# A hybrid Fourier and retention layer on eight cores: gate products between the first head's projections, decay tables behind the first group, Fourier copies shared with ACT

**Trace summary.** One profiled execution on the slowest core, in us unless ns is written; L12 is line 12 of the kernel. 1 busy time (PEld: TensorE's weight loads), 2 busy tenths in 40 slices (PEclk: granted clock), 3 DMA queues, 4 the chain that ended last, 5 costly groups with the idle time before them and its releaser, 6 DMA issues.

```text
span 830.9 us, 13668 instructions; the slowest of 8 cores (821.6 to 830.9 us)
## 1 busy us (share of the span) xinstructions
PE 635.9 (77%) x4272; PEld 364.6 (44%) x4272; DVE 413.4 (50%) x937; ACT 401.9 (48%) x767; POOL 106.1 (13%) x301
## 2 busy tenths in 40 slices
PE   0046755888979876879988898878888768699994
PEld 0033533555545533534444454645545435344442
DVE  0233343475765652521455566676656534313576
ACT  0547542466273651255476756373745511652432
POOL 4000002121212111000012122212121110000000
PEclk9999667999999997989999999999899978999998
DMA  8998007709996008160069987003000071600493
GB/s 125 225 253 223 1 2 95 109 3 172 156 158 98 2 1 123 42 164 2 4 160 216 200 133 100 2 2 102 1 1 2 0 117 43 134 14 1 148 330 156
DMA packets 31315, 79.38 MB, mean 96 GB/s; under 512 B 3846, under 2 KB 14598, under 8 KB 31116
## 3 DMA queue, kind: packets, MB, share of 16 engines
q0 software_dynamic: 15248, 28.88, 23.1%
q1 hardware_dynamic: 15996, 49.62, 22.6%
HBM read 77.99 MB, written 25.17 MB: 124 GB/s over the span
## 4 chain that ended last, share of the span: by engine, by line
PE 53%; ACT 14%; DVE 14%; issue 11%; DMA 6%; SPq 1%; DVEq 1%; ACTq 0%; POOL 0%; POOLq 0%
ACT R L877 13%; PE ps L636 12%; PE ps L706 10%; PE ps L522 7%; PE ps L620 6%; DVE R L1070 5%; DVE R L1062 5%; DMA R<-x 4%; PE ps L643 3%; PE ps L576 2%; DVE R L1066 2%; PE ps L663 2%; PE ps L566 2%; DMA R<-w_in 1%; DVE R L1067 1%
## 5 line engine op out<-in xcount | busy, mean ns | idle before, releaser
L877 ACT ACTIVATE R<-ps 128x384 bf16<-128x384 f32 (+6 forms) x348 | 207.6, 625 | 357.6 <-PE ps L636 108.5
L636 PE MATMUL ps<-R 128*128 128x384 bf16 x1024 | 196.0, 342 | 4.6 <-ACT R L877 4.5
L1062 DVE TENSOR_TENSOR R<-R 128x1024 bf16<-128x1024 bf16 (+4 forms) x212 | 111.8, 566 | 53.4 <-ACT R L877 45.0
L636 PEld LDWEIGHTS ps<-R 128*128 128x128 bf16 x1024 | 100.4, 102 | 67.2 <-issue 17.2
L706 PE MATMUL ps<-R 128*128 128x512 bf16 x512 | 113.3, 379 | 0.0
L486 POOL CAST R<-R 128x128 bf16<-128x128 f32 x240 | 70.4, 293 | 329.8 <-DVE R L1070 329.8
L1070 DVE SCALAR_TENSOR_TENSOR R<-R,ps 128x128 f32<-128x128 f32 x240 | 83.1, 346 | 44.6 <-DVE R L1070 27.1
L877 ACT ACTIVATE R<-R 128x512 bf16<-128x512 bf16 (+7 forms) x164 | 96.5, 625 | 8.4 <-DMA R<-x 4.0
L1062 DVE TENSOR_TENSOR R<-ps,R 128x512 bf16<-128x512 f32 (+2 forms) x82 | 50.7, 634 | 94.3 <-PE ps L551 66.9
L706 PEld LDWEIGHTS ps<-R 128*128 128x128 bf16 x512 | 49.3, 98 | 57.4 <-issue 0.9
L620 PE MATMUL ps<-R 128*128 128x512 bf16 x256 | 71.0, 428 | 0.0
(11 more groups left out here) (70 smaller groups left out, 543.8 us busy)
## 6 DMA issues: line engine op xcount, KB each, us to landing
R<-x SPq DMA_DIRECT2D x48, 512.0 KB, 6.7
out<-R POOLq DMA_DIRECT2D x16, 512.0 KB, 8.2
out<-R SPq DMA_DIRECT2D x16, 512.0 KB, 4.3
R<-w_in POOLq DMA_DIRECT2D x6, 1024.0 KB, 18.4
R<-w_ada POOLq DMA_DIRECT2D x8, 512.0 KB, 20.3
R<-w_out POOLq DMA_DIRECT2D x2, 2048.0 KB, 17.6
R<-R SPq DMA_DIRECT2D x64, 64.0 KB
R<-ctx SPq DMA_DIRECT2D x4, 512.0 KB, 11.6
```

The lines of the kernel that those rows point to most:

```text
L636: ins = e.matmul(ps[t % 2][:, 0:384], M.hT[:, ic, t * 128:(t + 1) * 128], W(ic, 1024 + h * 512, 1408 + h * 512), start=ic == 0, stop=ic == 7)
L877: return e.activation(out=out, in_=in_, func=func, **kw)
L1062: return e.tensor_tensor(out=out, in0=in0, in1=in1, op=op)
```

**Timings so far.**

| | us |
|---|---|
| median of 3 runs (832.03 to 836.05) | 834.33 |
| the profiled execution, its own time | 832.57 |
| its span on the slowest core (core 3; the cores span 821.6 to 830.9) | 830.9 |
| PE busy | 635.9 (77%) |
| DVE busy | 413.4 (50%) |
| ACT busy | 401.9 (48%) |
| POOL busy | 106.1 (13%) |

**Reference program.**

```python
h_c = modulate(rms_norm(ctx, g_pre), shift_c, scale_c)          # 256 context tokens
st_fwd, st_bwd = final retention states of k, v = h_c @ w_in    # both directions

h = modulate(rms_norm(x, g_pre), shift, scale)                  # 2048 tokens, width 1024
f_in, f_gate, q, k, v, r_gate = split(h @ w_in)                 # 512 columns each
q, k = axial_rotary(q) * QK_SCALE, axial_rotary(k)
ret = bidirectional_retention(q, k, v, decay_logit, st_fwd, st_bwd)   # 4 heads, chunks of 128
y = concat([fourier_branch(f_in, f_gate, w_fourier),
            group_norm(ret) * gn_gain * silu(r_gate)]) @ w_out
out = x + gate * rms_norm(y, g_post)

shift, scale, gate = split(silu(c) @ w_ada + b_ada)
fourier_branch: real(fft2 over tokens and 128 channels) @ w_fourier * silu(f_gate)
decay tables: exp(log_gamma * distance), per head and direction
```

**Modification.**

1. **Small loads.** SP issues only `cT` first, then the first four token tiles, then the other seven small loads, then the rest.
2. **Tables.** The decay tables become a part `TAB` on ACT and DVE, placed after the first four units' square sums and transposes and ahead of `ADA`. `silu(c)` waits for `cT` alone. Four tiles move in SBUF so that nothing overlaps.
3. **The norm's parts written out.** `NORM_FIRST` and `NORM` list every `SQ`, `RS`, `SCL`, `XT` and `EV`. The first projection comes ahead of `XT(4)`; a group's transposes stand one or two slots behind their scalings.
4. **Head 0.** Slots hold four `P`, one `RG`, four `P`, one `RG`, and so on (`HEAD0`), with its own table `EARLY0`.
5. **Loads of weights.** POOL issues head 1's weights after `xn0` 13 and the gate columns and head 2's weights after `xn0` 15, ahead of all casts.
6. **Context of head 0.** `CP`, `CV`, `S0` of head 0 use the ring's banks instead of banks 5, 6, 7.
7. **The drain.** For `r < U_ON_ACT = 9` ACT makes the copy `U(r)`, for both samples; DVE keeps `r = 9` to 15.

```diff
@@ sp_program
-    for out, in_ in ((M.cT, M.cT_d), (M.pn, M.cd["c_pn"]), (M.idx, M.cd["c_idx"]),
-                     (M.dl, M.dl_d.partition_broadcast(128)), (M.bT, M.bT_d),
-                     (M.gpre, M.gpre_d), (M.gn, M.gn_d), (M.qn, M.cd["c_qn"])):
-        dma(out=out, in_=in_).then_inc(s.up("small", s.total.get("small", 0), by=16), 16)
+    dma(out=M.cT, in_=M.cT_d).then_inc(s.up("cT", by=16), 16)
     for u in range(20):
         g, t = u // 4, u % 4
+        if u == 4:
+            for out, in_ in ((M.bT, M.bT_d), (M.gpre, M.gpre_d), (M.pn, M.cd["c_pn"]), (M.idx, M.cd["c_idx"]),
+                             (M.dl, M.dl_d.partition_broadcast(128)), (M.gn, M.gn_d), (M.qn, M.cd["c_qn"])):
+                dma(out=out, in_=in_).then_inc(s.up("small", s.total.get("small", 0), by=16), 16)
@@ pool_program
+    q.wait_ge(("xn0", 13))
+    load_head(0, 1)
+    q.wait_ge(("xn0", 15))
+    dma(out=M.WADG, in_=wada_v[:, :, 2048:3072]).then_inc(s.up("wadg", by=16), 16)
+    load_head(0, 2)
     def loads(b, h, sd, p):
-        if b == 0 and (h, sd, p) == (0, 0, 1):
-            load_head(0, 1)
-
-            q.wait_ge(("xn0", 15))
-            dma(out=M.WADG, in_=wada_v[:, :, 2048:3072]).then_inc(s.up("wadg", by=16), 16)
-            load_head(0, 2)
@@ tables of the order
-FIRST = {8: [("CP",), ("CK",), ("CV",)], 9: [("S0",)]}
+HEAD0 = [("P", 0), ("P", 1), ("P", 2), ("P", 3), ("RG", 0), ("P", 4), ("P", 5), ("P", 6), ("P", 7), ("RG", 1),
+         ("P", 8), ("P", 9), ("P", 10), ("P", 11), ("RG", 2), ("P", 12), ("P", 13), ("P", 14), ("P", 15), ("RG", 3)]
+NORM_FIRST = [("SQ", 0), ("SQ", 1), ("RS", 0), ("SCL", 0), ("SCL", 1), ("SQ", 2), ("SQ", 3), ("RS", 1), ("XT", 0),
+              ("XT", 1), ("SCL", 2), ("SCL", 3), ("XT", 2), ("XT", 3), ("TAB",), ("SQ", 4), ("SQ", 5), ("ADA",),
+              ("EV", 0), ("RS", 2), ("SCL", 4), ("SCL", 5)]
+NORM = {0: [("SQ", 6), ("XT", 4), ("XT", 5)], 1: [("SQ", 7), ("RS", 3), ("SCL", 6), ("SCL", 7)],
+        2: [("SQ", 8), ("XT", 6), ("XT", 7), ("EV", 1)], 3: [("SQ", 9), ("RS", 4)], 4: [("SCL", 8), ("SCL", 9)],
...
+        13: [("CP", 0), ("CK", 0), ("CV", 0), ("SQ", 18), ("SQ", 19), ("RS", 9), ("XT", 16), ("XT", 17), ("SCL", 18),
+             ("SCL", 19)], 14: [("S0", 0), ("XT", 18), ("XT", 19), ("EV", 4)]}
+EARLY0 = {5: [("R", 0)], 7: [("X", 0)], 9: [("QD", 0)], 10: [("R", 1)], 12: [("X", 1)], 13: [("QD", 1)],
+          15: [("R", 2), ("KV", 0, 0)], 16: [("ST", 0, 0), ("KV", 0, 1)], 17: [("X", 2), ("ST", 0, 1)],
+          18: [("QD", 2), ("R", 3), ("KV", 0, 2), ("SC", 0)], 19: [("PT", 0), ("X", 3), ("ST", 0, 2), ("SC", 1), ("PT", 1)]}
-NORM = {0: (8,), 1: (9,), 2: (10,), 3: (11,), 4: (12,), 5: (13,), 6: (14,), 7: (15,), 8: (16,), 9: (17,), 10: (18,),
-        11: (19,)}
@@ act_program, retention
         def F(r):
+            if r < U_ON_ACT:
+                q.wait_ge(("fproj", b, r), ("st1", b, r - 2) if r >= 2 else None)
+                act(M.U[r % 2], ps[r % 2][:, :], ACTF.Copy).then_inc(s.up("U0", b, r), 1)
             if r:
                 q.wait_ge(("st1", b, r - 1))
@@ dve_program, retention
         def F(r):
-            if r < 16:
-                q.wait_ge(("fproj", b, r), ("st1", b, r - 2) if r >= 2 else None)
-                ts(M.U[r % 2], ps[r % 2][:, :], 1.0, None, ALU.mult).then_inc(s.up("U", b, r), 1)
+            if U_ON_ACT <= r < 16:
+                q.wait_ge(("fproj", b, r), ("st1", b, r - 2))
+                ts(M.U[r % 2], ps[r % 2][:, :], 1.0, None, ALU.mult).then_inc(s.up("U1", b, r), 1)
```

More of the change, by code:

```diff
@@ L572, in CP @@
             for bb in range(NB):
-                q.wait_ge(bank.take(6 + bb, "cv", h))
+                k = 6 + bb if h else ring.next()
+                q.wait_ge(bank.take(k, "cv", h))
                 for t in range(2):
                     for ic in range(8):
-                        ins = e.matmul(ps[6 + bb][:, t * 256:(t + 1) * 256],
+                        ins = e.matmul(ps[k][:, t * 256:(t + 1) * 256],
                                        M.hTc[:, ic, bb * 256 + t * 128:bb * 256 + (t + 1) * 128],
@@ L582, in S0 @@
             q.wait_ge(("ck", h), ("cv", h))
-            q.wait_ge(bank.take(5, "S0", h))
+            k = 5 if h else ring.next()
+            q.wait_ge(bank.take(k, "S0", h))
             for bb in range(NB):
@@ L617, in F @@
             if r < 16:
-                q.wait_ge(bank.take(r % 2, "U", b, r))
+                q.wait_ge(bank.take(r % 2, "U%d" % (r >= U_ON_ACT), b, r))
                 for ic in range(8):
@@ L761, in do @@
             parts[name](*args)
[L763 to L781, removed]
     if b == 0:
-        for u in range(8):
-            norm(u)
+        for part in NORM_FIRST:
+            do(*part)
     for n in range(5):
         for i in range(20):
-            if n < 4 and i < 16:
+            if (b, n) == (0, 0):
+                name, k = HEAD0[i]
+                do(name, 0, k)
+            elif n < 4 and i < 16:
                 do("P", n, i)
@@ L797, in retention_order @@
             if n < 4:
-                for part in EARLY.get(i, ()):
+                for part in (EARLY if b or n else EARLY0).get(i, ()):
                     do(part[0], n, *part[1:])
@@ L803, in retention_order @@
             if b == 0 and n == 0:
[L804 to L807, removed]
+                for part in NORM.get(i, ()):
+                    do(*part)
             if b == 0 and (n, i) == (1, 3):
@@ L901, in retention, with TAB @@
     def retention(b):
+        def TAB():
+            q.wait_ge(("small", 96))
+            act(M.e1, M.dl, ACTF.Exp, scale=-1.0).then_inc(s.up("e1"), 1)
+            q.wait_ge(("e1",))
+            act(M.spl, M.e1, ACTF.Ln, bias=1.0).then_inc(s.up("spl"), 1)
+            q.wait_ge(("lg",))
+            act(M.gC, M.lg, ACTF.Exp, scale=128.0)
+            for h in range(4):
+                for sd in range(2):
+                    act(M.tmpQ[:, h, sd, :], M.qn[:, sd * 128:(sd + 1) * 128], ACTF.Exp, scale=M.lg[:, 4 * sd + h:4 * sd + h + 1])
+            for i, (lo, ic) in enumerate([(0, 4), (4, 1), (0, 2), (4, 3), (0, 0), (4, 5)]):
+                ins = act(M.kq[:, 4 * i:4 * i + 4], M.lg[:, lo:lo + 4], ACTF.Exp, scale=M.idx[:, ic:ic + 1])
+            ins.then_inc(s.up("kq"), 1)
+            for h in range(4):
+                q.wait_ge(("tmpD", h))
+                act(M.tmpD[h], M.tmpD[h], ACTF.Exp).then_inc(s.up("expD", h), 1)
         def SQ(u):
@@ L924, in CV @@
             for bb in range(NB):
-                ins = act(M.cv[:, bb, :, :], ps[6 + bb].rearrange("p (t i e) -> p t i e", t=2, i=2)[:, :, 1, :], ACTF.Copy)
+                k = 6 + bb if h else ring.next()
+                ins = act(M.cv[:, bb, :, :], ps[k].rearrange("p (t i e) -> p t i e", t=2, i=2)[:, :, 1, :], ACTF.Copy)
             ins.then_inc(s.up("cv", h), 1)
@@ L1028, in out @@
         out_order(b, OUT=OUT, ORS=ORS, SQ=SQ, RS=RS)
-    q.wait_ge(("small", 112))
+    q.wait_ge(("cT",))
     act(M.siluT, M.cT, ACTF.Silu).then_inc(s.up("siluT"), 1)
[L1033 to L1046, removed]
     for b in range(NB):
@@ L1092, in retention, with TAB @@
     def retention(b):
+        def TAB():
+            q.wait_ge(("spl",))
+            ts(M.lg, M.spl, -1.0, None, ALU.mult).then_inc(s.up("lg"), 1)
+            q.wait_ge(("lg",))
+            for h in range(4):
+                chain(ts(M.tmpD[h], M.pn[:, 0:128], M.lg[:, h:h + 1], None, ALU.mult))
+                stt(M.tmpD[h], M.pn[:, 128:256], M.lg[:, 4 + h:5 + h], M.tmpD[h], ALU.mult, ALU.add).then_inc(
+                    s.up("tmpD", h), 1)
+            q.wait_ge(("kq",))
+            ts(M.QD, M.tmpQ, QK_SCALE, None, ALU.mult)
+            for h in range(4):
+                q.wait_ge(("expD", h))
+                ts(M.DT[:, h, :], M.tmpD[h], QK_SCALE, None, ALU.mult).then_inc(s.up("DT", h), 1)
         def RS(k):
@@ L1130, in CK, with S0 @@
             ins.then_inc(s.up("ck", h), 1)
+        def S0(h):
+            if h == 0:
+                ring.next()
         def GT():
```

33 lines of the change are left out of this document (11 added, 22 removed), and 4 rows, old and new, of the table NORM.

**Estimate beforehand.** Bounds named: DMA at the start, hand-overs in head 0, PE and DVE taking turns in the drains. 832.57 less 16 (head 0) and 17 per drain is 782.6; forecast 784, own range 774 to 790, full range 773 to 803.

**Outcome.** Faster: a run takes 4.6% less time than it did.

| | before | after |
|---|---|---|
| median of 4 runs, us | 833.33 | 795.23 |
| lowest to highest | 832.03 to 836.05 | 794.46 to 815.65 |
| ratio of the times, 95% interval | | 0.9542 (0.9515 to 0.9568) |
| the profiled execution, its own time | 832.57 | 794.46 |
| its span on the slowest core | 830.9 (core 3) | 792.9 (core 7; the cores span 788.1 to 792.9) |

The run of 815.65 was disturbed on the chip and is left out of the ratio. The changed kernel is 38 us faster; 784 were forecast, and 795 lies in the range 773 to 803.

What follows compares the result with a forecast made beforehand.

Steps and rivals of the forecast that it cites:

- The start: Before head 0, bound by DMA: small loads land by 42, and the first projection waits for head 0's weights until 59.1.
- Head 0 up to P(12): Head 0, followed along ACT with four table loads more (5.1 us): P(12) starts about 120.7.
- From P(12) to head 1: End of head 0: PE's remaining work and 2 us for one rotary; head 1 starts at 136, not 152.02, gain 16.
- Head 1's weights: Step to head 1: load issued about 93 instead of 128.68, so PE's idle of 9.06 us goes.
- The drain's waits for DVE: Drain, F(0) to F(9): of 12.0 us of PE's waits for DVE, 2 to 3 us of waits stay.
- term of 17: Drain, F(0) to F(9), each sample: 24.5 us instead of 41.8, a gain of 17, bounds 5.5 and 19.7.
- what is late next: Drain, once PE and DVE stop taking turns: the scan that directly follows its product, 2 to 3 us of waits.
- rival (d): Drain: X(r) waits for the shuffle of X(r-4), copies U stand behind it and PE stops; slower, 838; chance 0.03.
- (a): Drain: waits go but the clock stays low or scans remain the pace; 11 per sample, 795; chance 0.17.
- (b): Head 0: gain 8 instead of 16, ACT fullest and projections waiting for a Silu's bank; 790; chance 0.12.
- (c): Drain does not shorten, because the bank, not DVE's order, holds PE; only 16 to 20 come, 815; chance 0.04.
- (e): Head 0, ACT: each table switch costs twice 1.28 us because the engine empties first; 789; chance 0.02.

Runs made afterwards that it cites:

- Experiment 8: The changed kernel with the seven other small loads ahead of the token tiles again: 793.7 us, ratio 0.9557.
- experiment 9: The kernel of experiment 1 with head 0's small product KV(0, 2) moved behind the transposes X(3): 779.86 us, ratio 0.9391.
- experiment 7: The changed kernel with head 1's weights, the gate columns and head 2's weights issued as late as before: 806.6 us, ratio 0.9714.
- experiment 1: The changed kernel with the w_out load issued only after the drain's copy X(15), for both samples: 783.84 us, ratio 0.9409.
- experiment 6: The changed kernel with head 0's four gates of sample 0 passed through Copy instead of Silu: 788.35 us, ratio 0.9483.

**Why the prediction was right and wrong, by its steps.**

- **The start.** Right: small loads 42.33 (forecast 42), first projection 57.26 (59.1), held by `w_in` for 16.61 us. Experiment 8 confirms that the early tiles bring nothing.
- **Head 0 up to P(12).** Right in sum: 119.75 (120.7), from an account that went instruction by instruction along ACT. P(4) was to start at 75.9 behind the first Silu, and it starts at 74.88 behind it. The four more table loads in this stretch came as counted; the fifth lies in the start, where it costs nothing that can be seen, as the first projection waits for its weights.
- **From P(12) to head 1.** This step failed: 15.3 us were forecast, and it took 20.15. The sum held PE's work and 2 us of waiting for one rotary. The waits were 3.98: 2.69 for the ring's bank that a scan still reads, which the sum did not have (experiment 9 gives 1.8 us back), and 1.29 for a copy of ACT. PE's work was longer too, as it was partly at the low clock behind its waits: the four projections took 7.2 instead of 5.2 to 6.5, with 2.72 for P(12) behind a wait of 3.24, and the small products and transposes 3.6 instead of 2.5, with 1.01 for the eight behind the wait of 2.69 where the same eight took 0.61 at 129.59.
- **Head 1's weights.** Right: no idle for `w_in` at the step to head 1, and without the move 14 us are lost (experiment 7). The sum had credited it with 9.06 and the hand-overs with the rest. In truth all of the 13 us need the move, since nothing else can show while the weights are late.
- **The drain's waits for DVE.** Right: 12.0 became 0.5, and PE's waits for L1080 are 0.3, under the 3 us named. With the load out of the way the stretches are 23.85 and 24.21 against a forecast of 24.5.
- **The drain as it ran.** The term of 17 was mis-sized: 11.9 and 11.2 came. The failed step is "what is late next". The prediction named the scan, and it is the shuffle. Its rival (d) describes what happened: `X(r)` waits for the shuffle of `X(r-4)`, `U` stands behind it, and PE stops. It was priced only as a landing that is slow in all slots, where it happens once per sample and costs 6 to 7 us of the drain's stretch (29.90 and 31.18, against 23.85 and 24.21 in experiment 1). It stood at 0.03, with "nothing in the rows gives a shuffle's landing" for it, and against it that PE's waits in the old drain name DVE, which says nothing of a drain whose shuffles start earlier. But the trace of before held the `w_out` load, issued 8.4 us after F(0) and 17.6 long, and the first shuffle 21.6 after F(0) (experiment 1). A drain whose first slots are shorter brings the shuffles into the load.
- **The sign named for a miss.** The prediction called itself wrong if PE waits for ACT's copies `U`. PE does wait for ACT, 4.2 us, because of the shuffle, so by its own sign the drain's step missed.
- **The rivals.** (a), a low clock, gave 795, and the measured time is 795.23. That is largely a coincidence: the waits for scans are gone, and although the clock is 0.94 and 0.89, with `w_out` late it is 1.00 on the same work. The low clock followed from the stop for the shuffle and is the smaller part of its cost (1.9 of 6.0 us in sample 0). (b) is half true: head 0 gave 12.1, between its 8 and the 16, and the hand-over ahead of P(12) was not where it was lost. (c) fell. (e) fell: a load in head 0 costs about 1.1 us (experiment 6), not 2.6.
- **The range.** Its own range of 774 to 790 missed; the full range held, as it took in cases that were not the cause. The shortfall of both drains comes from the same load, issued at the wrong moment in either sample, so they fail together. That the total lies in the range is not a sign that each term was right.

**What to carry to other kernels.**

When a stretch gets shorter, list the DMAs issued in and just ahead of it, with issue time and length, and lay them over the new stretch: the bulk load that the small transfers used to follow may now lie beside them. When a copy is moved to another engine, look at what stands ahead of it in that engine's order, as it inherits every wait there. And ask of each group of edits which one of them the others hang on: here all that head 0 gained needed a load issued 34 us earlier (94.40, not 128.68), and a table switched back and forth took 5 us of the gain.

**What the runs showed of the hardware.**

- A 2 MB load on POOL's queue holds back 64 KB transfers between partitions on SP's queue: 145 packets in 10 us beside it (of 512 in the transfers issued), 679 alone; a landing of about 10.6 us (issued 303.13, awaited until 313.78), where without the load ACT waits for none of them.
- Small packets take a queue more than half the time of large ones: 52 per us came where 4 KB packets come at 30 per us.
- A table load takes 1.28 us, and the Silu starts 1.29 us after the load did (72.85 to 74.14), as in the earlier trace rows.
